# Products with V on quarter tiles of the array, placed after a step's second score group

## What was changed

A V product contracted over 128 keys in a 128-row by 64-column tile. Now each is two products of 64 keys in 64-row by 64-column tiles, 16 matmuls for a step in place of 8. The two halves of the keys write to different banks at any time, and swap banks in a second round of 8 (`values_b`); the first round of a step (`values_a`) is issued right behind the second round of the step before, with a semaphore so that the two rounds of one step don't overlap. A step with a filler now has V products too; they stand after the second score group and before `fold`, in every step in which there is one to do.

```diff
-                if s in slot:
-                    continue
-                ahead = 2 if s + 1 in slot and i + 1 < n else 1
-                upto = min(pn, max(-(-pn * (i + ahead) // n), i + ahead + pn - RS + 1))
-                av_mid[s] = [batches[b - 1]["s0"] + v for v in range(done, upto)]
+                upto = min(pn, max(-(-pn * (i + 1) // n), i + 2 + pn - RS))
+                new = [batches[b - 1]["s0"] + v for v in range(done, upto)]
+                at = 0 if s in slot else len(new) // 2
+                av_mid[s], av_end[s] = new[:at], new[at:]
                 done = max(done, upto)
...
-            def values(s):
+            def half_values(s, cfg, first):
+                stp = steps[s]
+                sl, j = stp["chunk"] % NV, stp["j"]
+                lo = 128 if stp["half"] else 0
+                for q in range(2):
+                    for kh in range(2):
+                        pp = 2 * (cfg if kh == 0 else 1 - cfg) + q
+                        rows = slice(kh * 64, (kh + 1) * 64)
+                        for rh in range(2):
+                            c0 = (pp // 2) * 512 + (pp % 2) * 256
+                            w0 = (2 * (pp // 2) + rh) * 512 + (pp % 2) * 256
+                            h = 2 * pp + rh
+                            ins = e.matmul(O[rh * 64:(rh + 1) * 64, c0 + lo:c0 + 256], lhsT=V[rows, sl, j * 512 + h * 64:j * 512 + (h + 1) * 64],
+                                           rhs=LW[rows, s % RS, w0 + lo:w0 + 256], start=(stp["i"] == 0 and first and q == 0), stop=True,
+                                           tile_position=(kh * 64, rh * 64), skip_group_check=True)
+                return ins
+
+            def values_a(s):
...
+                half_values(s, stp["i"] % 2, True).then_inc(va_rdy, 1)
+
+            def values_b(s):
+                stp = steps[s]
+                e.wait_ge(va_rdy, s + 1)
+                half_values(s, 1 - stp["i"] % 2, False).then_inc(av_rdy, 1)
+                if stp["i"] + 1 < batches[stp["b"]]["n"]:
+                    values_a(s + 1)
...
                     first_pass(s, 0)
+                    if i == 0 and b:
+                        values_a(prev["s0"])
                     for v in av_mid.get(s, []):
-                        values(v)
+                        values_b(v)
                     if s in slot:
                         filler(s)
                     first_pass(s, 1)
+                    for v in av_end.get(s, []):
+                        values_b(v)
                     if i > 0:
                         fold(s - 1)
-                    for v in av_end.get(s, []):
-                        values(v)
```

More of the change, by code:

```diff
@@ L778, in phase_sb @@
             "za_rdy", "lp_rdy", "fold_rdy", "cs_rdy", "base_rdy", "arg_rdy", "w_rdy", "av_rdy", "oacc_rdy", "oo_rdy"))
+        va_rdy = T.sem("b_va_rdy")
         bra_rdy, brb_rdy, yo_rdy, ev_rdy, mg_rdy = (T.sem("f_" + n) for n in ("bra_rdy", "brb_rdy", "yo_rdy", "ev_rdy", "mg_rdy"))
@@ L886, in phase_sb @@
                 s = bt["s0"] + i
-                if s in slot:
-                    continue
-                ahead = 2 if s + 1 in slot and i + 1 < n else 1
-                upto = min(pn, max(-(-pn * (i + ahead) // n), i + ahead + pn - RS + 1))
-                av_mid[s] = [batches[b - 1]["s0"] + v for v in range(done, upto)]
+                upto = min(pn, max(-(-pn * (i + 1) // n), i + 2 + pn - RS))
+                new = [batches[b - 1]["s0"] + v for v in range(done, upto)]
+                at = 0 if s in slot else len(new) // 2
+                av_mid[s], av_end[s] = new[:at], new[at:]
                 done = max(done, upto)
-            while done < pn:
-                av_end.setdefault(bt["s0"] + n - 1, []).append(batches[b - 1]["s0"] + done)
-                done += 1
         def cols(t, nb, half):
@@ L1142, in carry @@
                 return ins
-            def values(s):
+            def half_values(s, cfg, first):
[15 more added lines that the diff above has]
+            def values_a(s):
                 stp = steps[s]
                 bt = batches[stp["b"]]
-                sl, j = stp["chunk"] % NV, stp["j"]
+                sl = stp["chunk"] % NV
                 if stp["i"] == 0:
@@ L1270, in pe_prog @@
                         tri(s, x).then_inc(arg_rdy, 1)
+            values_a(batches[-1]["s0"])
             for s in range(batches[-1]["s0"], len(steps)):
-                values(s)
+                values_b(s)
             bank_of = [0, 1, 2, 3, 6, 7]
```

## What the kernel has to compute

```python
z = jnp.einsum('bhqd,bhkd->bhqk', qb, k) * scale
visible = (kpos[None, :] < qp[:, None]) & key_ok[None, :]
log_1m = jnp.where(visible, jax.nn.log_sigmoid(-z), 0.0)
later = lax.cumsum(log_1m, axis=3, reverse=True) - log_1m
w = jnp.where(visible, jnp.exp(jax.nn.log_sigmoid(z) + later), 0.0)
return jnp.einsum('bhqk,bhkd->bhqd', w.astype(v.dtype), v)
```

## Baseline

| | before |
|---|---|
| time, median of 3 runs | 1820.72 us (1817.86 to 1823.42) |
| span of the profiled execution, slowest core | 1818.7 us |
| spans of the 8 cores in it | 1801.2 to 1818.7 us |
| mean granted TensorE clock, dies 0 and 1 | 0.978, 0.976 |
| TensorE busy | 1678.2 us (92%) |
| ScalarE busy | 1397.7 us (77%) |
| V products, line 1159 | 2368 matmuls, 162.3 us busy |
| branch A's softplus, line 1415 | 592 activations, 542.0 us busy, 33.7 us idle before them |
| branch A's exp, line 1422 | 592 activations, 522.0 us busy, 13.8 us idle before them |

### Profiler output for the unedited kernel

The page is one execution under the profiler, slowest core; times in us unless marked ns, Lnnn a source line. Parts: engine busy times, 40 slices in busy tenths (PEclk is TensorE's granted clock), DMA queues, the critical chain, the costliest instruction groups (busy, mean ns, idle before and its releaser), DMA issues.

```text
span 1818.7 us, 38814 instructions; the slowest of 8 cores (1801.2 to 1818.7 us)
## 1 busy us (share of the span) xinstructions
PE 1678.2 (92%) x14192; PEld 741.9 (41%) x14192; DVE 529.8 (29%) x790; ACT 1397.7 (77%) x1681; POOL 403.0 (22%) x557
## 2 busy tenths in 40 slices
PE   3699999999999989999999999999999999999996
PEld 1344444443444334334333334344333344344435
DVE  2356766655000020223213223123124031222312
ACT  1456666544333699999999999999999999999990
POOL 2223332223443130012111112121002021122322
PEclk9899999999999899999999999999999999999998
DMA  9744656324664384476678575687437385777794
GB/s 199 204 142 146 168 151 162 102 83 82 119 116 95 100 178 123 116 146 119 162 176 141 138 159 123 162 166 145 120 91 148 107 165 155 143 158 133 161 193 89
DMA packets 264629, 253.89 MB, mean 140 GB/s; under 512 B 132896, under 2 KB 223136, under 8 KB 264320
## 3 DMA queue, kind: packets, MB, share of 16 engines
q0 software_dynamic: 138800, 94.14, 30.8%
q1 hardware_dynamic: 124928, 156.98, 30.0%
q10 hardware_dynamic: 720, 0.29, 0.1%
HBM read 241.13 MB, written 42.21 MB: 156 GB/s over the span
## 4 chain that ended last, share of the span: by engine, by line
PE 54%; ACT 27%; issue 12%; DMA 5%; DVE 1%; ACTq 0%; POOL 0%; POOLq 0%; DVEq 0%; SPq 0%
PE ps L83 23%; ACT b_LW L1422 18%; PE b_Z L1085 9%; PE b_Z L1159 6%; ACT b_LW L1415 6%; PE b_Z L1119 4%; PE b_Z L1179 3%; PE b_Z L1170 3%; DMA xs<-hT 3%; PE psr L83 1%; PE b_Z L1128 1%; PE b_Z L1090 1%; DMA b_V<-v_d 1%; DMA Wk<-w_in 1%; PE lg L339 1%
## 5 line engine op out<-in xcount | busy, mean ns | idle before, releaser
L1415 ACT ACTIVATE b_LW<-b_Z 128x1024 bf16<-128x1024 f32 (+1 forms) x592 | 542.0, 987 | 33.7 <-PE b_Z L1085 16.5
L1422 ACT ACTIVATE b_LW<-b_Z 128x1024 bf16<-128x1024 f32 (+1 forms) x592 | 522.0, 975 | 13.8 <-PE b_Z L1128 13.5
L1085 PE MATMUL b_Z<-b_QT,b_KT 64*128 64x256 bf16 (+1 forms) x4736 | 411.9, 270 | 66.3 <-ACT b_LW L1415 32.9
L1085 PEld LDWEIGHTS b_Z<-b_QT,b_KT 64*128 64x128 bf16 x4736 | 161.3, 94 | 352.2 <-issue 342.9
L1128 PE MATMUL b_Z<-b_LW,b_cb 128*128 128x512 bf16 (+1 forms) x1184 | 293.8, 371 | 0.0
L1345 DVE CAST b_CS<-b_Z 128x512 bf16<-128x512 f32 (+1 forms) x127 | 79.2, 624 | 448.3 <-PE b_Z L1119 448.3
L83 PE MATMUL ps<-xwo,wt 128*128 128x512 bf16 x896 | 197.9, 381 | 4.3 <-ACT fo L693 3.6
L1021 POOL TENSOR_TENSOR f_mg<-f_m 128x512 bf16<-128x512 f32 (+1 forms) x40 | 41.9, 1047 | 599.6 <-DVE f_m L1312 598.7
L1159 PE MATMUL b_Z<-b_LW,b_V 128*64 128x256 bf16 (+1 forms) x2368 | 162.3, 281 | 8.4 <-DMA b_V<-v_d 6.5
L1128 PEld LDWEIGHTS b_Z<-b_LW,b_cb 128*128 128x128 bf16 x1184 | 92.0, 98 | 126.7 <-issue 59.4
L1347 DVE TENSOR_TENSOR b_CS<-b_Z,b_base 128x512 bf16<-128x512 f32 x152 | 105.0, 691 | 126.5 <-PE b_Z L1119 126.5
(11 more groups left out here) (103 smaller groups left out, 1433.4 us busy)
## 6 DMA issues: line engine op xcount, KB each, us to landing
b_KT<-kt_d SPq DMA_DIRECT2D x138, 512.0 KB, 4.8
b_V<-v_d SPq DMA_DIRECT2D x69, 512.0 KB, 6.2
xs<-hT SPq DMA_DIRECT2D x15, 2048.0 KB, 12.0
f_wr<-w_br POOLq DMA_DIRECT2D x37, 256.0 KB, 7.6
v_d<-vo POOLq DMA_DIRECT2D x65, 128.0 KB, 2.9
kt_d<-kto POOLq DMA_DIRECT2D x64, 128.0 KB, 2.0
g_d<-fo POOLq DMA_DIRECT2D x64, 128.0 KB, 2.1
f_wr<-w_out POOLq DMA_DIRECT2D x32, 256.0 KB, 7.3
```

Of the source, the lines that this page charges most:

```text
L1085: ins = e.matmul(z[:, c0 + lo:c0 + 256], lhsT=KT[rh * 64:(rh + 1) * 64, sl, pp * 512 + j * 128:pp * 512 + (j + 1) * 128], rhs=QT[rh * 64:( ...
L1415: e.activation(out=cols(LW[:, s % RS, x * 1024:(x + 1) * 1024], 2, half), in_=cols(first_pass_bank(x), 2, half), func=AF.Softplus).then_in ...
L1422: e.activation(out=cols(LW[:, s % RS, x * 1024:(x + 1) * 1024], 2, half), in_=cols(second_pass_banks(s)[:, x * 1024:(x + 1) * 1024], 2, ha ...
```

## Timing with the edit

The kernel now needs 2.2% more time.

The kernel after takes 1860.69 us (median of three runs, 1859.38 to 1869.64) against 1820.14 us: 1.0223 times as long, 95% interval 1.0196 to 1.0249, or some 40 us more.

The account below looks back on a forecast made before the run. In branch A's first passes TensorE was taken to bound steps with fillers, ScalarE those without. With the pair unchanged and 6 us gained at the heads, 1820.7 - 6 gave about 1815 us, range 1789 to 1845.

Parts of the forecast that it names:

- TensorE sets the pace where there are fillers: Branch A's first passes: TensorE bounds filler steps at 3.92 us per two; without fillers ScalarE, 0.925 us an activation.
- I expect the 3.92 us to stay: First passes with fillers: two steps, from one filler to the next, keep their 3.92 us after the change.
- the later place in a step: First passes without fillers: V products standing later cost nothing, as TensorE has 0.19 us to spare in a step.
- Two quarter products stream as long as one half product: V products: with four tiles side by side, a step's 16 matmuls stream as long as the 8 did, about 0.5 us.
- Eight changes of tile shape: Pair of steps: eight shape changes before and after; one V pair is pulled apart, one pair of score groups joined.
- Heads gain: Heads of first passes, less V work before the second score group: 16 heads, up to 0.5 us each, 6 us taken.
- Up to 28 us more: Scores and V products, both on 64 rows, follow with less gap: 0.25 us a pair, 28 us over 112 slots.
- The strongest way to the other side: Quarter V matmuls issued no faster than some 40 ns add 31 us, giving 1852 us; chance of slower 0.33.

## Afterwards

### Why the prediction was wrong

The main cause of the 2.2%: the new order of the V products leaves one step of each pair with less TensorE work than ScalarE needs to hand back a score bank. The change puts V products into the steps that already hold a filler, and takes a step's worth of them out of the steps between. Before, the two kinds of step were equal (core 1, the first score group of three steps, the first step with a filler):

```profile
1452.64 0.39 PE L1085 MATMUL b_Z<-b_QT,b_KT 64*128 64x256 bf16 x4
...
1454.59 0.39 PE L1085 MATMUL b_Z<-b_QT,b_KT 64*128 64x256 bf16 x4
...
1456.56 0.39 PE L1085 MATMUL b_Z<-b_QT,b_KT 64*128 64x256 bf16 x4
```

That is 1.95 us with a filler and 1.97 us with two V products, 3.92 us a pair. Now the step with filler needs 2.51 us of TensorE and the other 1.43 us, less than it can take: a score group has to wait until ScalarE has read the same bank of the step before, and that lap (score group, activation of 0.92 us, two hand-overs) measured 1.66 us with the change and in every order tried in which ScalarE ended it. A pair became 2.51 + 1.66 = 4.17 us. What TensorE saves in the short step it can't carry over, since each bank holds one step only. When the softplus read 640 of its 1024 columns and nothing else was changed, so that activations could follow each other 0.60 us apart in place of 0.92, the pair fell to 3.94 us. With the old tiles in the new place the kernel took 1859.17 us, the whole loss.

Point by point:

- *TensorE sets the pace where there are fillers, at 3.92 us a pair; ScalarE where there are none.* Right for the kernel before. The failing step hangs on it:
- *"So I expect the 3.92 us to stay, and the later place in a step to be absorbed where ScalarE leads."* This is what failed, in both halves. It took the pair as a sum of TensorE's work, which the order doesn't alter. The sum did stay (3.94 us, measured with the short activation). But the order decides how much work lies in each lap of a score bank, and a lap with less than 1.66 us of it is filled up with waiting. Moving only the old products, in pairs as before, from between the score groups to behind the second one made the pair 4.60 us and the kernel 1880 to 1883 us. Moving only one of the two, still with no V product beside a filler, made the pair 4.17 us. Nor was the later place absorbed where ScalarE leads: the late first pass without fillers took 34.60 us before and 35.71 us after on cores with the full clock throughout.
- *Two quarter products stream as long as one half product.* Right: 16 of them take 0.56 us and 8 of the old ones 0.55. In a first pass on half the columns (128 of 256), 16 took 0.35 us. The Trainium skill, "TensorEngine Tiling (Array Packing)", section "Key Properties", says that tiles work independently and that loads and matmuls on different tiles run in parallel. The trace agrees: two at a time, as before, 16 would take about twice the 0.55 us.
- *Eight changes of tile shape before and after.* Consistent with 3.92 and 3.94 us of work, though no run counted them one by one.
- *Heads gain up to 8 us, 6 us taken.* From ScalarE's first activation to its second, the 16 heads together gained 3.3 us, part of it with a higher clock; at the third activation 0.3 us of it was left.
- *Up to 28 us more if scores and V products, both on 64 rows now, follow each other with less of a gap.* They don't: V products start 0.32 us behind the score group before them in both kernels. The sum was also off: 3.92 - 3.70 is 0.22 us a pair, or 25 us.
- *The strongest way to the other side: quarter products that can't be issued faster than some 40 ns, 1852 us.* The direction came true by another mechanism, and that 1852 us lies near the measured time is luck; issue was no limit, with 22 ns each (0.35/16).

Of the 36.6 us in the first passes, 33.5 us lie in the intervals between fillers. Three of the four passes without fillers took 0.7 to 1.3 us longer each at the full clock, which is about what remains; there one activation in four starts 0.14 us late, with the old tiles in the new place too, so the place does it; which wait it is was not tried. TensorE's time at its lower clock level of 1.2 GHz in the first passes, from the granted clock, was 38 to 57 us a core before and 51 to 91 us after, and cores with more of it had longer first passes; how much of the loss it makes up is open. Of the 4 us at the end, only 1.3 lie in the last products (17.0 us before, 18.3 after, median of the cores). Each of them must now wait for its own first round, and they follow 0.79 us apart, where 12 old ones in a row took 5.43 us, 0.45 each; but before, TensorE idled 5.3 us among them for a load of V, and after, only 0.3 us (core 4), so most of this doesn't show. The rest of the 4 us lies behind the last product and stays open: it is there with the old tiles in the new place as well.

### What to carry to other kernels

Where two engines hand a bank to and fro, work out for each bank the time of a lap (producer, hand-over, consumer, hand-over) and the producer's work within that lap, step by step. In this kernel the period was the sum of the larger of the two, for the worst bank, and not the producer's total: worked out ahead so, 4.6 us with both old products behind the second score group and 4.17 us with one between and one behind were both measured. Independent work that fills gaps should be spread so that every lap of every bank holds about the same; putting V products with a filler cost the full difference, even though nothing was added. The old order, one long filler or two short products between the same two score groups, was balanced to 0.02 us.

### What the runs showed of the hardware

Four quarter tiles side by side stream as well as two half tiles, down to 128 columns a matmul (16 in 0.35 us, 22 ns each with its load). A semaphore from TensorE to itself is dear: between two rounds in direct succession it shows as 0.16 us of idling, and the products of one step take 0.79 us in place of 0.56. A row of the timeline that merges several activations can hide ScalarE's waiting: four in 3.98 us, where activations with their input ready start 0.92 us apart and the last takes 1.02 us, 3.78 us in all.
